# Every third prompt slot's copy of the transposed probabilities out of PSUM, by ScalarE and not by VectorE

### What does this kernel compute?

```python
def sink_attend(q, k, v, bias, valid, sinks):
    scale = HEAD_DIM ** -0.5
    logits = jnp.einsum('...qkgd,...jkd->...kgqj', q, k).astype(jnp.float32) * scale + bias
    logits = jnp.where(valid, logits, -1e30)
    sink = sinks.astype(jnp.float32).reshape(N_KV_HEADS, GROUP)[:, :, None, None]
    m = jnp.maximum(jnp.max(logits, axis=-1, keepdims=True), sink)
    p = jnp.exp(logits - m)
    probs = p / (jnp.sum(p, axis=-1, keepdims=True) + jnp.exp(sink - m))
    return jnp.einsum('...kgqj,...jkd->...qkgd', probs.astype(v.dtype), v)
```

### What does the change do?

Slots 4, 7, 10, ..., 34 (eleven of the 32 prompt slots) get their copy from ps4 to PTs on ScalarE, in turn t after the exponentials of slot t and ahead of the statistic. VectorE leaves it out in these slots. A semaphore at_ca counts ScalarE's copies, at_cp VectorE's, and TensorE waits for the one that belongs to the slot, both before it transposes into ps4 again and before it multiplies with V.

```diff
+    CPA = [t_ for t_ in range(4, NS) if t_ % 3 == 1]
+    def copied(e, t):
+        if t in CPA:
+            e.wait_ge(at_ca, CPA.index(t) + 1)
+        else:
+            e.wait_ge(at_cp, t + 1 - len([u for u in CPA if u < t]))
...
             if SLOTS[t][0] == "s":
                 e.tensor_copy(pt[0:4, 256:512], ptb[0:4, 256:512])
                 e.tensor_copy(pt[:, 0:256], ptb[:, 0:256]).then_inc(at_cp, 1)
-            else:
+            elif t % 3 != 1:
                 e.tensor_copy(pt, ptb).then_inc(at_cp, 1)
...
                 exps(t)
             if t == 1:
                 gate_copy(8)
+            if 4 <= t - 2 < NS and (t - 2) % 3 == 1:
+                e.wait_ge(at_tr, t - 1)
+                e.wait_ge(at_pv, t - 3)
+                e.activation(PTs[t % 2], ps[4].bitcast(BF16), AF.Identity).then_inc(at_ca, 1)
...
             if t >= 1:
-                e.wait_ge(at_cp, t)
+                copied(e, t - 1)
...
             kind, qb, m = SLOTS[t]
-            e.wait_ge(at_cp, t + 1)
+            copied(e, t)
```

More of the change, by code:

```diff
@@ L219, in build_program @@
                                                              sem("gm_rg"), sem("gm_gn"), sem("gm_tr"), sem("gm_cp"))
-    qs_v = sem("qs_v")
+    qs_v, at_ca = sem("qs_v"), sem("at_ca")
     at_qk, at_mx, at_ea, at_ex, at_es, at_nr = (sem("at_qk"), sem("at_mx"), sem("at_ea"), sem("at_ex"), sem("at_es"),
```

### Where does the old version spend its time?

One profiled execution on the slowest core, in us unless ns is written; L12 is line 12 of the kernel. 1 busy time (PEld: TensorE's weight loads), 2 busy tenths in 40 slices (PEclk: granted clock), 3 DMA queues, 4 the chain that ended last, 5 costly groups with the idle time before them and its releaser, 6 DMA issues.

```text
span 1777.3 us, 30026 instructions; the slowest of 8 cores (1763.5 to 1777.3 us)
## 1 busy us (share of the span) xinstructions
PE 1489.5 (84%) x11348; PEld 815.1 (46%) x11348; DVE 602.3 (34%) x1474; ACT 424.6 (24%) x866; POOL 152.3 (9%) x196
## 2 busy tenths in 40 slices
PE   2356969988667995249999999999999999999992
PEld 1135857555544442024444444444444444444452
DVE  0041135346982005742200242232332422323354
ACT  2342122344663333431132101101001011010132
POOL 1000123000000000000000000000000000000024
PEclk9987989995557996569999999999999999999996
DMA  9999967876665437514545445445454454444149
GB/s 212 218 164 163 168 108 117 140 118 111 111 108 144 68 70 153 220 30 71 94 72 93 73 72 93 73 71 96 72 95 72 72 95 72 72 71 72 24 57 145
DMA packets 90524, 184.36 MB, mean 104 GB/s; under 512 B 5984, under 2 KB 13008, under 8 KB 90384
## 3 DMA queue, kind: packets, MB, share of 16 engines
q0 software_dynamic: 77488, 149.43, 52.5%
q1 hardware_dynamic: 10592, 24.09, 4.8%
q10 hardware_dynamic: 2304, 8.91, 1.2%
HBM read 304.54 MB, written 18.31 MB: 182 GB/s over the span
## 4 chain that ended last, share of the span: by engine, by line
PE 70%; DVE 9%; DMA 8%; issue 4%; SPq 4%; ACT 1%; POOL 1%; DVEq 0%; POOLq 0%; another core or an unknown queue 0%; ACTq 0%
PE ps L1300 27%; PE ps L1311 27%; PE ps L1263 7%; DMA ring<-wada_u 5%; PE ps L1126 4%; DVE S L639 2%; DMA XT<-xT 2%; PE ps L1119 2%; SPq L354 2%; DVE rtm L721 1%; DVE tmpb L740 1%; DVE OT L724 1%; DMA mrep<-wsT 1%; SPq L340 1%; PE ps L1031 1%
## 5 line engine op out<-in xcount | busy, mean ns | idle before, releaser
L1300 PE MATMUL ps<-H2T,fring 128*128 128x512 bf16 (+1 forms) x3072 | 475.7, 318 | 36.8 <-ACT H2T L979 36.8
L1311 PE MATMUL ps<-HID,fring 128*128 128x512 bf16 (+3 forms) x3072 | 482.1, 318 | 0.0
L1300 PEld LDWEIGHTS ps<-H2T,fring 128*128 128x128 bf16 x3072 | 231.3, 98 | 280.9 <-issue 40.6
L1311 PEld LDWEIGHTS ps<-HID,fring 128*128 128x128 bf16 x3072 | 238.6, 98 | 236.3 <-issue 1.2
L767 DVE TENSOR_TENSOR ACC<-ps,ACC 128x512 f32<-128x512 f32 (+2 forms) x336 | 170.9, 533 | 240.8 <-PE ps L1311 240.8
L988 ACT ACTIVATE rl<-ps 128x512 f32<-128x512 f32 (+1 forms) x192 | 84.0, 471 | 690.9 <-PE ps L1300 690.6
L756 DVE TENSOR_TENSOR HID<-rl 128x512 bf16<-128x512 f32 (+1 forms) x192 | 97.3, 534 | 385.0 <-ACT rl L988 385.0
L1119 PE MATMUL ps<-ring,HT 128*128 128x256 bf16 (+1 forms) x1008 | 117.9, 281 | 16.9 <-ACT gtmp L858 10.6
L431 POOL DMA_DIRECT2D fring<-wff_u x64 | 47.4, 740 | 900.5 <-PE ps L1300 366.1
L1119 PEld LDWEIGHTS ps<-ring,HT 128*128 128x128 bf16 (+1 forms) x1008 | 101.5, 102 | 31.9 <-issue 19.0
L1031 PE MATMUL ps<-siluT,ring 128*128 128x17 bf16 x1344 | 42.0, 174 | 70.8 <-DMA ring<-wada_u 67.9
(11 more groups left out here) (176 smaller groups left out, 1028.5 us busy)
## 6 DMA issues: line engine op xcount, KB each, us to landing
fring<-wff_u POOLq DMA_DIRECT2D x64, 1024.0 KB, 8.6
ring<-wada_u POOLq DMA_DIRECT2D x42, 1024.0 KB, 16.1
ring<-win_u POOLq DMA_DIRECT2D x12, 1024.0 KB, 11.5
XT<-xT SPq DMA_DIRECT2D x16, 608.0 KB, 37.0
xc<-xT SPq DMA_DIRECT2D x16, 544.0 KB, 13.4
yT<-OT ACTq DMA_DIRECT2D x16, 544.0 KB, 12.7
ring<-wout_u POOLq DMA_DIRECT2D x8, 1024.0 KB, 9.3
fring<-wada_u POOLq DMA_DIRECT2D x6, 1024.0 KB, 8.5
```

What stands on the lines that cost most here:

```text
L1300: i = e.matmul(ps[FBANK[(1, G)]][:, 0:n], w[:, kc, j % 2, :], H2T[:, kc, o:o + n], start=kc == 0, stop=kc == 15)
L1311: i = e.matmul(ps[FBANK[(2, G)]][:, 0:n], w[:, k8, (m % 4) * 128:(m % 4 + 1) * 128], HID[:, (g * 8 + k8) % 16, o:o + n], start=k8 == 0, st ...
```

### How fast was the old version?

| | |
|---|---|
| median of 3 runs | 1779.2 us (1779.04 to 1780.01) |
| profiled execution, its own time | 1778.82 us |
| its span, slowest core | 1777.3 us |
| spans of the 8 cores | 1763.5 to 1777.3 us |
| granted TensorE clock, mean of the cores | 0.897 to 0.905 |
| TensorE matmul busy, whole span | 1489.5 us (84%) |
| VectorE busy | 602.3 us (34%) |
| ScalarE busy | 424.6 us (24%) |
| copy PTs<-ps of a prompt slot on VectorE | 32 times, median 692 ns, first start 424.0 us, last 543.9 us |

### Did it help?

Change in run time: -0.47%.

The changed kernel took 1771.9 us (median) against 1779.9 us for the kernel before: ratio 0.9953, interval 0.9935 to 0.997, so 8.4 us less. The traced run took 1773.25 us, its slowest core 1771.7 us (core 6).

What follows compares the result with a forecast made beforehand. The prediction took VectorE to bound the attention: ten moved copies at 0.61 us give 6.1 us, less 0.3 in the drain and 0.2 for a slot without slack, so 1779.2 - 5.6 = 1773.6 us, range 1770.5 to 1777.5.

Steps and rivals of the forecast that it cites:

- The direction: Whole kernel: faster by over 0.2%, chance 0.76, against 0.18 for within 0.2%.
- the limiting engine: Attention, 430 to 550 us: VectorE is almost never free, 103.73 of 120 us busy.
- the mechanism in the attention: Attention: taking the 0.69 us copy out of VectorE's queue brings its next score passes forward by about 0.61 us.
- main term: Attention slots with a moved copy: ten copies at 0.61 us each give 6.1 us.
- forecast gain of 5.6 us: Whole kernel: 5.8 us from the copies, less 0.2, taking 1779.2 to 1773.6 us.
- Each moved copy gives 0.61 us.: VectorE in attention: the operation behind the copy starts 0.61 us after it, so score passes come 0.61 us earlier.
- Ten copies count, and the last costs 0.3 us in the drain.: Attention: ten of eleven copies gain 0.61 us each; slot 34's, after the score passes, costs 0.3 us.
- TensorE's transposes start 0.7 us later, and it can bear that.: Slot after a moved copy: transposes wait for ScalarE's copy, some 0.7 us later; 1.36 us of slack just covers it.
- the 0.2 us allowed for that: Attention: 0.2 us taken off the gain for a slot with a modulation unit that meets no slack.
- The gain reaches the end.: After attention: a TensorE stage begins when attention ends, so the whole 5.6 us should reach the kernel's end.
- The slower side.: Slots after moved copies: TensorE sets the pace, VectorE waits about 0.9 us in each of eleven; 1782.5 us, slower chance 0.06.

### Why was the prediction right, and by which reasons?

The time forecast was 1773.6 us (range 1770.5 to 1777.5), the measured 1771.9 us. The direction, the limiting engine and the mechanism in the attention were right. The sum was not: its main term was a third too large, and a second gain of 3.2 us was not in it. The forecast gain of 5.6 us stands against 4.7 us in the attention; that the whole came to about 8 us is owed to the clock in the MLP, which the forecast did not look at, and that the time stayed in the range all the same was in part luck.

**Main cause.** The attention is paced by VectorE, and each copy taken from it shortens the turn. The prompt's score passes (VectorE's passes of bias and maximum, from the first to the last) went from 128.70 to 123.99 us on the mean of the cores. This is the direct gain, 4.7 us of about 8; 4.2 us of it are nine turns (rounds of the loop, one for each slot) that each became 0.46 or 0.47 us shorter. The other 3.2 us came in the MLP, which the change doesn't touch: TensorE's clock no longer fell in one wait near its end (some 2.4 us on the mean) and rose sooner after its start, at 3.1 and not 4.7 us on the mean (0.8 us, an estimate: half of those 1.6 us, since the work goes at half the clock until then). Filling that wait with 13 multiplications whose result nobody reads kept the clock up on all eight cores of the kernel before: its MLP then took 968.2 and not 970.4 us from the first to the last product, and the kernel was faster by the ratio 0.9988 (0.9978 to 0.9998). In the changed kernel the clock was up in the wait anyway, and the same filling left the MLP at 967.1 us. The two filled kernels took 1773.94 and 1768.98 us, 5.0 us apart; without the filling they were 7.5 us apart (ratio 0.9958).

**"Each moved copy gives 0.61 us."** Too large: it gave 0.46 to 0.47. I took the distance from the copy's start to the next start. But the operation behind it doesn't follow the one ahead of the copy at once: it starts 0.32 us after that one's start, 0.16 us after its end, where with the copy between them it started 0.78 us after. That gap had been hidden behind the copy; what makes it is open. With ten of the copies done by neither engine the nine turns were just as long as with ScalarE doing them, so the missing 0.15 us is not ScalarE's lateness.

**"Ten copies count, and the last costs 0.3 us in the drain."** Nine counted. In turn 6, which lost the first of the moved copies, VectorE waits for TensorE's sample products: it was idle 1.67 us there before, 2.37 us after, and the turn took 5.74 us in both. The drain, from the last score pass to the first product of the output projection, was 0.08 us longer, not 0.3. Nine times 0.47 is 4.2 us; some 0.6 us more came from turns 26 and 31, which moved no copy (the last part of this text).

**"TensorE's transposes start 0.7 us later, and it can bear that."** Right, and so was the reckoning that a turn with a modulation unit (a piece of another projection that TensorE does in between) has hardly more slack than it needs. In one turn the transposes started 1.65 us behind the start of a small sum of VectorE, and 1.01 us in the kernel before, so 0.64 us later. In another, turn 22, which the forecast had read in the trace of before, TensorE's scores had ended 1.36 us before VectorE took them; after the change they ended 0.14 us before, which is what they do where VectorE waits for them. That turn took 3.63 us, and 3.56 with the copies done by neither engine. So one turn did meet no slack, and it cost 0.05 to 0.07 us of the 0.2 us allowed for that.

**"The gain reaches the end."** Right, and more than that. What I had not looked at was how the stages behind depend on when they start. The steps of the clock did not keep their distance to the work: in the kernel before, the clock rose 4.4 to 5.2 us after the MLP's start and fell in a 3.4 us wait of TensorE at its end on all eight cores; with all that 5 us earlier, it rose at 2.5 to 3.5 us and did not fall in that same wait. The Trainium skill, "TensorE: Matmul & The Clock Gate", section "What's actually happening", says that the gate's watch runs freely and does not restart with a kernel, so that the point of the step depends on where the work lands in it. The traces agree in this much: in one and the same program (the changed kernel with VectorE held up ahead of the attention) three cores had the early rise and no fall (967.0 to 967.2 us from the MLP's first to its last product) and five the late rise and the fall (969.5 to 969.9 us). So it is not the edit itself that shortens the MLP.

**The slower side.** It needed VectorE to wait some 0.9 us for TensorE in each turn behind a moved copy. But for the 0.05 us of turn 22 those turns were no longer than before; it did not come about.

Not settled: a stall of 2.1 us in the kernel before, meant to bring its MLP against the clock's steps as in the changed kernel, did so on two cores of eight only, and the kernel took 1780.26 us beside 1777.95 (ratio 1.0011, interval 0.9989 to 1.0034). Holding the changed kernel up by about 4.7 us brought the fall back on five cores of eight (1776.55 us, ratio 0.9997 to the kernel before). I can tell after the fact what the clock did, but could not place it to within the fraction of a microsecond that decides.

### What carries over to other kernels?

A copy moved off the pacing engine is worth the difference between the two start-to-start distances (with and without it), not its own length: look for a turn where its two neighbours stand without it, and count only turns in which that engine doesn't wait anyway. When one stage changes by some microseconds, a later wait of TensorE (here one of 3.4 us) may win or lose a fall of the clock, here worth 2.4 us on the mean, without being touched; compare the granted clock in such waits before crediting the edit. Where such a wait is known, independent matrix products in it can take the luck out: 13 of them gave the kernel before 2.1 us (ratio 0.9988, interval 0.9978 to 0.9998).

### What did the hardware show that I had not expected?

- In waits of nearly equal length the clock fell in some and not in others: it fell in one of 3.37 us on core 0 before, and not in one of 3.37 us on core 1 of the changed kernel held up; it fell in one of 3.53 us on core 7 of that kernel, and not in one of 3.53 us on core 6 of the changed kernel. The price of a fall: 2.76 and not 1.46 us for the eight products behind it, 1.3 us, and more where the clock stayed low longer, 2.4 us over the MLP on the mean of the cores.
- The position of the clock's steps against the work was nearly the same on the eight cores of a run (rises within 1.0 us of each other after the MLP's start, before and after), though the cores reached the MLP up to 15 us apart, each counted from its own first instruction. In the two kernels with a stall and the one without the copies the cores fell into two groups, with rises at 2.7 to 3.2 and at 5.1 to 6.0 us. What fixes it was not tried.
- Turns of VectorE with pauses of about 0.3 us come and go with position: turn 26 took 3.75, 3.45 and 3.78 us and turn 31 3.95, 3.60 and 3.95 us in the kernel before, the changed one and the changed one held up. The kernel before, held up, had turn 31 at 3.60 us too, so that gain is not one of the moved copy as such. In turn 26 before, VectorE stood for 0.21 us ahead of its next score pass with nothing to wait for:

```profile
504.91 0.42 DVE L680 TENSOR_TENSOR Of<-ps,st 128x256 f32<-128x256 f32 x1
...
505.54 0.48 DVE L639 CUSTOM_DVE_ANT_0 S<-ps,biasP,nsinkP 128x256 f32<-128x256 f32 x1 [0.21 <-issue]
```

The cause is open; it makes up 0.6 us of the 4.7.
